# Gate and up projections of a feed-forward block as seven block products instead of eight, with the inner layer in four groups

### What does this kernel compute?

```python
def swiglu(h, w_gu, w_down):
    gate, up = jnp.split(h @ w_gu, 2, axis=-1)
    return (jax.nn.silu(gate) * up) @ w_down

def trunk_layer(x, mod, p, ctx):
    shift, scale, gate = mod[:, :, :, 0], mod[:, :, :, 1], mod[:, :, :, 2]
    h = modulate(x, shift[:, :, 0], scale[:, :, 0])
    x = layer_norm(ALPHA * x + 0.5 * gate[:, :, 0] * swiglu(h, p['ffn_w_gu'][0], p['ffn_w_down'][0]),
                   p['ln_g'][0], p['ln_b'][0])
    h = modulate(x, shift[:, :, 1], scale[:, :, 1])
    u, state = token_mixing(h, p, ctx)
    x = layer_norm(ALPHA * x + gate[:, :, 1] * u, p['ln_g'][1], p['ln_b'][1])
    h = modulate(x, shift[:, :, 2], scale[:, :, 2])
    x = layer_norm(ALPHA * x + 0.5 * gate[:, :, 2] * swiglu(h, p['ffn_w_gu'][1], p['ffn_w_down'][1]),
                   p['ln_g'][2], p['ln_b'][2])
    return x, state
```

### Which lines change?

From the fifth gate/up job of each block on (18 of 22), gate and up of both token halves are treated as a 2x2 block product. The weight tile has blocks by gate or up and by even or odd feature tile; the activations have blocks by token half and by even or odd feature tile. Seven block products replace the eight: each has 4 feature tiles and 3 split products, 12 matmuls, so 84 in a job. VectorE makes four sums of weight blocks in each job (512 columns each) and five sums of results (320 columns each), and once for each block four sums of activation blocks; the sums are split into high and low like the rest, so a job splits 7 weight blocks of 512 columns (3584) where it split one raw tile of 2048 columns before. The inner layer is in four groups of 6, 6, 5 and 5 tiles instead of two of 11: 32 down jobs of 36 or 30 matmuls in place of 16 of 66. Scaling of the residual moves into the down jobs of the first group. The loops of the gate/up jobs are written out. Most of the constants are loaded once a layer, after the first layer norm's variance, into a space that the feed-forward blocks otherwise use.

```diff
-FG = FT // 2
-GROUP_JOBS = FG + KT_M
-FFN_JOBS = 2 * GROUP_JOBS
 HALF = TOK // 2
+PAIRS = KT_M // 2
+GROUPS, FG, PLAIN = (6, 6, 5, 5), 6, 4
...
+def ffn_jobs():
+    jobs, counts, seen = [], dict(gate=0, fast=0, single=0, down=0), 0
+    for g, size in enumerate(GROUPS):
+        for i in range(size):
+            kind = "plain" if len(jobs) < PLAIN else "fast"
+            jobs.append(dict(kind=kind, g=g, i=i, c=len(jobs) % 2 if kind == "plain" else 0, hid=counts["gate"], single=counts["single"], fast=counts["fast"]))
+            counts["gate"] += 1
+            counts["single" if kind == "plain" else "fast"] += 1
+        for m in range(KT_M):
+            jobs.append(dict(kind="down", g=g, m=m, size=size, hid=counts["gate"], single=counts["single"], down=counts["down"], fast=counts["fast"]))
+            counts["single"] += 1
+            counts["down"] += 1
+    return jobs, counts
+JOBS, N_OF = ffn_jobs()
+FFN_JOBS = len(JOBS)
...
+        WHI = [w_split[:, 0:RAW], w_split[:, 5 * 2 * PAIRS * P:5 * 2 * PAIRS * P + RAW]]
+        WLO = [raw_split[:, i * RAW:(i + 1) * RAW] for i in range(2)]
+        WQH, WQL = (w_split[:, i * 7 * PAIRS * P:(i + 1) * 7 * PAIRS * P].rearrange("p (s j c) -> p s j c", s=7, j=PAIRS) for i in range(2))
+        THI, TLO = (x[:].rearrange("p (q j t) -> p q j t", q=4, j=PAIRS) for x in (t_hi, t_lo))
+        DHI, DLO = ([x.rearrange("p (j e) t -> p j e t", e=2)[:, 0:3, 0, HALF:HALF + 2 * P],
+                     w_split[:, at:at + 6 * P].rearrange("p (j t) -> p j t", j=3)]
+                    for x, at in ((HHI, 5 * RAW // 2), (HLO, 5 * RAW // 2 + 6 * P)))
...
+        WSUM = arena[:, 0:2 * PAIRS * P].rearrange("p (s j c) -> p s j c", s=2, j=PAIRS)
+        TSUM = arena[:, 3072 + 4 * PAIRS * HALF:3072 + 8 * PAIRS * HALF].rearrange("p (q j t) -> p q j t", q=4, j=PAIRS)
...
+                            before = JOBS[n - 2]
+                            if before["kind"] == "plain":
+                                sp.wait_ge(s["f_done"], b["f_done"] + before["single"] + 1)
+                            elif before["kind"] == "fast":
+                                sp.wait_ge(s["wq_lo"], b["wq_lo"] + 4 * before["fast"] + 4)
                             else:
-                                sp.wait_ge(mod_row, mod_at[l, 15] + 1)
+                                sp.wait_ge(s["w_lo"], b["w_lo"] + before["single"] + 1)
+                            if jb["kind"] != "down":
+                                fill_raw(l, sub, n % 2, jb["hid"] * P)
...
+                    def seventh(par, bank, w, xhi, xlo, fresh):
+                        out = banks[:, 4 * par + bank, 0:HALF]
+                        for j in range(PAIRS):
+                            mm(out, WQL[:, w, j], xhi[:, j], start=fresh and j == 0, stop=False, skip_group_check=True)
+                            mm(out, WQH[:, w, j], xlo[:, j], start=False, stop=False, skip_group_check=True)
+                            ins = mm(out, WQH[:, w, j], xhi[:, j], start=False, stop=j == PAIRS - 1, skip_group_check=True)
+                        ins.then_inc(s["m_done"], 1)
+                    def fast_gate_up(par, fast):
+                        h = lambda x, e, t: x.rearrange("p (j e) t -> p j e t", e=2)[:, :, e, t * HALF:(t + 1) * HALF]
+                        pe.wait_ge(s["wq_lo"], b["wq_lo"] + 4 * fast + 1)
+                        seventh(par, 0, 0, h(HHI, 0, 0), h(HLO, 0, 0), True)
+                        if fast == 0:
+                            pe.wait_ge(s["h_lo"], b["h_lo"] + KT_M + PAIRS)
+                        pe.wait_ge(s["wq_lo"], b["wq_lo"] + 4 * fast + 2)
+                        seventh(par, 1, 1, THI[:, 2], TLO[:, 2], True)
+                        seventh(par, 2, 2, THI[:, 0], TLO[:, 0], True)
+                        pe.wait_ge(s["wq_lo"], b["wq_lo"] + 4 * fast + 3)
+                        seventh(par, 3, 4, THI[:, 1], TLO[:, 1], True)
+                        pe.wait_ge(s["wq_lo"], b["wq_lo"] + 4 * fast + 4)
+                        pe.wait_ge(s["m1_copied"], b["m1_copied"] + fast + 1)
+                        seventh(par, 0, 5, h(HHI, 1, 0), h(HLO, 1, 0), False)
+                        pe.wait_ge(s["c_made"], b["c_made"] + 5 * fast + X5)
+                        seventh(par, 2, 3, h(HHI, 1, 1), h(HLO, 1, 1), False)
+                        pe.wait_ge(s["c_made"], b["c_made"] + 5 * fast + C22)
+                        seventh(par, 3, 6, THI[:, 3], TLO[:, 3], False)
...
+                    def first_part_hi(n):
+                        fast = JOBS[n]["fast"]
+                        act.wait_ge(raw_loaded[n % 2], b["raw_loaded"] + 32 * (n // 2 + 1))
+                        if JOBS[n - 1]["kind"] == "fast":
+                            act.wait_ge(s["m_done"], b["m_done"] + 7 * (fast - 1) + 1)
+                        else:
+                            act.wait_ge(s["f_done"], b["f_done"] + JOBS[n]["single"] - 1)
+                        f(WQH[:, 0], RAWQ[n % 2][:, 0, :, 0]).then_inc(s["wq_hi"], 1)
+                    def sums_hi(n):
+                        act.wait_ge(s["s_made"], b["s_made"] + 4 * JOBS[n]["fast"] + 2)
+                        f(WQH[:, 1:3], WSUM).then_inc(s["wq_hi"], 1)
+                    def rest_hi(n):
+                        fast = JOBS[n]["fast"]
+                        if JOBS[n - 1]["kind"] == "fast":
+                            act.wait_ge(s["m_done"], b["m_done"] + 7 * (fast - 1) + 6)
+                        else:
+                            act.wait_ge(s["f_done"], b["f_done"] + JOBS[n]["single"])
+                        act.wait_ge(s["s_made"], b["s_made"] + 4 * fast + 4)
+                        f(WQH[:, 3:5], RAWQ[n % 2][:, :, :, 0]).then_inc(s["wq_hi"], 1)
+                        act.wait_ge(s["m_done"], b["m_done"] + 7 * fast)
+                        f(WQH[:, 5:7], RAWQ[n % 2][:, :, :, 1]).then_inc(s["wq_hi"], 1)
+                    def tile_pair(j):
+                        if j:
+                            act.wait_ge(s["t_made"], b["t_made"] + j)
+                        for e in range(2):
+                            m = 2 * j + e
+                            for g, (_, t0, n) in enumerate(SEGS):
+                                ins = f(HX[:, e, t0:t0 + n], X[:, m, t0:t0 + n], ACT.Identity, scale=scale[:, m, g:g + 1], bias=shift[:, m, g:g + 1])
+                        ins.then_inc(s["hx_ready"], 1)
+                    def token_sums_hi(j):
+                        act.wait_ge(s["t_made"], b["t_made"] + j + 1)
+                        f(THI[:, :, j], TSUM[:, :, j]).then_inc(s["h_hi"], 1)
...
+                            f(SQS[:, 0:HALF], banks[:, 4 * (n % 2), 0:HALF]).then_inc(s["m1_copied"], 1)
+                        if ahead == "fast":
+                            first_part_hi(n + 1)
+                            if n == 3:
+                                token_sums_hi(3)
+                            sums_hi(n + 1)
...
+                            act.wait_ge(s["m_done"], b["m_done"] + 7 * fast + 5)
+                            act.wait_ge(s["hid_lo"], b["hid_lo"] + JOBS[n]["hid"])
+                            f(GATE[:, 0, 0:HALF], banks[:, 4 * (n % 2), 0:HALF], ACT.Silu)
+                            act.wait_ge(s["c_made"], b["c_made"] + 5 * fast + C12)
+                            f(GATE[:, 0, HALF:TOK], GATE[:, 0, HALF:TOK], ACT.Silu).then_inc(s["gated"], 1)
...
+                    def s1(n):
+                        r = RAWQ[n % 2]
+                        if JOBS[n - 1]["kind"] == "fast":
+                            dve.wait_ge(s["m_done"], b["m_done"] + 7 * (JOBS[n]["fast"] - 1) + 3)
+                        v.tensor_tensor(WSUM[:, 1], r[:, 1, :, 0], r[:, 1, :, 1], ALU.add).then_inc(s["s_made"], 1)
+                    def s2_s3(n):
+                        r = RAWQ[n % 2]
+                        dve.wait_ge(s["s_made"], b["s_made"] + 4 * JOBS[n]["fast"] + 1)
+                        v.tensor_tensor(WSUM[:, 0], WSUM[:, 1], r[:, 0, :, 0], ALU.subtract).then_inc(s["s_made"], 1)
+                        v.tensor_tensor(r[:, 1, :, 0], r[:, 0, :, 0], r[:, 1, :, 0], ALU.subtract).then_inc(s["s_made"], 1)
+                    def s4(n):
+                        r = RAWQ[n % 2]
+                        dve.wait_ge(s["s_made"], b["s_made"] + 4 * JOBS[n]["fast"] + 3)
+                        v.tensor_tensor(r[:, 0, :, 0], r[:, 0, :, 1], WSUM[:, 0], ALU.subtract).then_inc(s["s_made"], 1)
+                    def token_sums(j):
+                        dve.wait_ge(s["hx_ready"], b["hx_ready"] + j + 1)
+                        link(v.tensor_tensor(TSUM[:, 0:2, j], HX[:, :, HALF:TOK], HX[:, 0].rearrange("p (h t) -> p h t", h=2), ALU.subtract))
+                        link(v.tensor_tensor(TSUM[:, 2, j], HX[:, 1, HALF:TOK], TSUM[:, 0, j], ALU.subtract))
+                        v.tensor_tensor(TSUM[:, 3, j], HX[:, 1, 0:HALF], TSUM[:, 2, j], ALU.subtract).then_inc(s["t_made"], 1)
+                    def token_sums_lo(j):
```

(168 more changed lines are left out.)

443 lines of the change are left out of this document (203 added, 240 removed).

### What did one profiled run look like?

The page is one execution under the profiler, slowest core; times in us unless marked ns, Lnnn a source line. Parts: engine busy times, 40 slices in busy tenths (PEclk is TensorE's granted clock), DMA queues, the critical chain, the costliest instruction groups (busy, mean ns, idle before and its releaser), DMA issues.

```text
span 3018.7 us, 47220 instructions
## 1 busy us (share of the span) xinstructions
PE 2909.7 (96%) x20433; PEld 2630.1 (87%) x20433; DVE 1318.1 (44%) x1898; ACT 922.2 (31%) x1286; POOL 32.3 (1%) x32
## 2 busy tenths in 40 slices
PE   6999999998999999999999999999999999999997
PEld 6999999676757899999989999987776688999997
DVE  3223225445766722322552322364366765223236
ACT  3222222423455422122242222233235534222223
POOL 0000000000000000000000000001000000000000
PEclk9999999999999999999999999999999999999998
DMA  8323234113220422322532232331131213223221
GB/s 297 88 62 85 72 105 151 37 39 94 90 91 14 123 66 60 95 69 85 160 122 70 68 84 77 116 113 56 28 125 52 84 29 112 69 68 86 77 58 54
DMA packets 359740, 259.07 MB, mean 86 GB/s; under 512 B 27232, under 2 KB 310180, under 8 KB 359460
## 3 DMA queue, kind: packets, MB, share of 16 engines
q1 hardware_dynamic: 359588, 256.85, 28.2%
HBM read 253.25 MB, written 3.57 MB: 85 GB/s over the span
## 4 chain that ended last, share of the span: by engine, by line
PE 90%; DVE 5%; ACT 1%; issue 1%; SPq 1%; DMA 1%; DVEq 0%; ACTq 0%; PEldq 0%
PE banks L758 59%; PE banks L668 12%; PE banks L1298 4%; PE banks L615 1%; PE banks L1240 1%; PE banks L894 1%; PE banks L1278 1%; PE banks L1066 1%; PE banks L1261 1%; DVE x_res L1953 1%; PE banks L1233 1%; DMA w_slots<-in_ffn_w_gu 1%; DVE x_res L1977 1%; PE banks L960 1%; PE banks L945 1%
## 5 line engine op out<-in xcount | busy, mean ns | idle before, releaser
L758 PE MATMUL banks<-h_hi,w_split 128*128 128x320 f32 x5312 | 1170.8, 309 | 2.2 <-DVE mod L1763 2.2
L758 PEld LDWEIGHTS banks<-h_hi,w_split 128*128 128x128 f32 x5312 | 889.0, 188 | 2.9 <-issue 2.9
L758 PE MATMUL banks<-h_lo,w_split 128*128 128x320 f32 x2656 | 820.7, 309 | 0.0
L758 PE MATMUL banks<-hid_hi,w_split 128*128 128x320 f32 x2816 | 624.0, 309 | 0.1
L1815 DVE TENSOR_TENSOR w_split<-w_slots,w_split 128x2048 fp32r<-128x2048 f32 x152 | 348.4, 2292 | 429.9 <-ACT w_split L1342 429.7
L1342 ACT ACTIVATE arena<-banks 128x640 f32<-128x640 f32 (+8 forms) x336 | 170.8, 536 | 1186.5 <-PE banks L758 886.6
L758 PEld LDWEIGHTS banks<-h_lo,w_split 128*128 128x128 f32 x2656 | 498.6, 188 | 0.0
L758 PEld LDWEIGHTS banks<-hid_hi,w_split 128*128 128x128 f32 x2816 | 471.9, 188 | 1.7 <-issue 1.2
L1342 ACT ACTIVATE w_split<-w_slots 128x2048 fp32r<-128x2048 f32 (+1 forms) x164 | 302.4, 1846 | 435.4 <-PE banks L758 397.0
L758 PE MATMUL banks<-hid_lo,w_split 128*128 128x320 f32 x1408 | 435.1, 309 | 0.0
L1897 DVE TENSOR_TENSOR arena<-arena,banks 128x640 f32<-128x640 f32 x88 | 72.2, 820 | 748.6 <-ACT arena L1342 748.5
(11 more groups left out here) (282 smaller groups left out, 2672.7 us busy)
## 6 DMA issues: line engine op xcount, KB each, us to landing
w_slots<-in_ffn_w_gu SPq DMA_DIRECT2D x176, 512.0 KB, 5.1
arena<-in_w_mod SPq DMA_DIRECT2D x14, 2048.0 KB, 12.0
w_slots<-in_ffn_w_down SPq DMA_DIRECT2D x64, 384.0 KB, 3.3
w_slots<-in_ffn_w_down SPq DMA_DIRECT2D x64, 320.0 KB, 4.0
h_mod<-in_w_mod SPq DMA_DIRECT2D x8, 2048.0 KB, 8.1
w_slots<-in_w_mod SPq DMA_DIRECT2D x8, 2048.0 KB, 8.6
mixed<-in_w_mod SPq DMA_DIRECT2D x6, 2048.0 KB, 9.3
w_slots<-in_w_in SPq DMA_DIRECT2D x6, 2048.0 KB, 8.0
```

The lines of the kernel that those rows point to most:

```text
L758: ins = mm(banks[:, b0 + hf, 0:HALF], w[:, k, :], x[:, k, t], start=w is wlo and k == 0, stop=w is whi and x is hi and k == kt - 1, skip_g ...
```

### What were the times without the change?

| | |
|---|---|
| time, median of three runs | 3021.15 us |
| the profiled execution | 3020.45 us, span 3018.7 us |
| TensorE (matmul) busy | 2909.7 us, 96% of the span |
| VectorE busy | 1318.1 us, 44% |
| ScalarE busy | 922.2 us, 31% |
| granted TensorE clock | 0.991 of full |
| DMA | 259.07 MB, mean 86 GB/s |
| chain that ended last | TensorE 90%, of which the feed-forward matmuls (L758) 59%; VectorE 5% |

### Faster or slower?

Faster: a run takes 3.0% less time than it did.

The kernel after takes 2929.13 us (median of four runs, 2927.29 to 2931.24), the kernel before 3021.13 us. The ratio is 0.9696, with a 95% interval of 0.9679 to 0.9712: faster by 92 us. The forecast was 2924 us, between 2898 and 2965.

A forecast was written before the change was run, and what follows sets the result against it. The prediction took TensorE to bound the feed-forward blocks. From 3021 us it took 127 for saved matmuls, added 22 for the eighth down jobs' waits and 8 for slips and turns: 2924 us, between 2898 and 2965.

The forecast's parts named there:

- 864 matmuls at 146.8 ns, all on the path: Gate/up jobs: 12 matmuls fewer in each of 18 jobs in four blocks, saving 126.8 us if VectorE keeps up.
- VectorE keeps up: New gate/up job: 11.3 us of VectorE splits and sums beside 12.3 us of TensorE matmuls, margin about 1 us.
- the estimate: VectorE instructions in feed-forward blocks: about 0.15 us plus 1.05 ns a column, giving 11.3 us for a new job.
- The eighth down job waits for VectorE: Last group of each block: down jobs shrink to 4.4 us beside 10.7 us on VectorE; about 5.5 us lost, 22 in four.
- 8 us in all for small slips and the turns between groups: Whole kernel: a charge of 8 us added for small slips and for the turns between groups.
- the term of 4.4 us: Last group of each block: a down job with 30 matmuls was taken to last 4.4 us, against 9.7 before.
- The other side: New jobs: VectorE runs 2.1 us over the 12.3 us slot, 72 jobs return 151 us, ending near 3067; slower 0.04.

### Why was the prediction right, and which term was too small?

The measured outcome is 92 us less (3021.1 to 2929.1 us) because 864 matmuls fewer run, each 146.7 ns of an unbroken stream: 126.7 us. 33 us of it are given back, nearly all behind the fifth down job of the last group of each block. There VectorE centres the residual for the layer norm, and the eighth down job waits until it is done. The forecast, 2924 us, was right in its mechanism. That it came within 5 us is in part luck: the wait was put 3 us too high, and the lump of 8 us for everything else, for which no row had been read, about 6 us too low.

- *864 matmuls at 146.8 ns, all on the path: 127 us.* Right. In the kernel after a turn through six new jobs and eight down jobs takes 116.16 us for 792 matmuls, 146.7 ns each, with no wait of TensorE in the list.
- *VectorE keeps up, 11.3 us of work in a gate/up job of 12.3.* Right in kind, somewhat high: it idles for 0.73 and 1.27 us in such a job, so it works 10.3 us. Instructions run back to back overlap a little in the records, and a sum of 320 columns took 479 to 488 ns, where the estimate had 0.5 us. (One row that the estimate was said to fit, 545 ns for 320 columns, belongs to another operation and lies 0.06 us off it; no term used it.) The Trainium skill (VectorE: DVE Perf Modes, section "The TRN2 errata") gives (N + 151) / 0.96 ns for a float32 `tensor_tensor` of N columns, 691 ns at 512; the trace has 682 to 691.
- *The eighth down job waits for VectorE, 22 us in four blocks.* Right cause, and the gaps themselves are 4.5, 3.9, 4.5 and 6.0 us, 18.9 in sum. With the centring cut to 8 tokens of a tile the kernel took 2909.2 us, 20 less, while the same cut in the kernel before changed nothing (3021.3 us). The reason is the length of a down job: 9.7 us before, 4.4 after, beside 10.7 us of centring and squares. The eighth job needs the sixth's banks, so two jobs run beside this work. Before, VectorE was done with the sixth's sum 1.4 us before the eighth job began (512.64 and 514.03 us); after, TensorE stood waiting for it.
- *8 us in all for small slips and the turns between groups.* This term was too small, and its content was not named. A turn costs nothing where no wait is in the list, and a wait of 0.8 us for late down weights stands ahead of one job of block one. The rest held two things. First the clock: TensorE idles 4 to 6 us in the gap, the granted clock falls, to a mean of 0.73, 0.72, 0.60 and 0.66 in the eighth job, and that job took 6.2, 6.1, 7.3 and 6.7 us. With the seventh job computed twice, so that the gap was filled, the granted clock there was 1.00 and the job took 4.7 us in each block (the term of 4.4 us leaves out the run-in and the end); the clock costs the difference, 7.7 us in sum. Second, in the second block, VectorE's order of work: it stood 3.9 us for the next block's weights, whose DMA left behind 2 MB of modulation weights, and the finished eighth job waited 4.8 us for its sum into the residual.
- *Do the terms close?* Nearly, in sum, and less well by block. The readings give 18.9 + 7.7 + 4.8 = 31.4 of the 33.0 us. Taken away by edits, the loss is smaller: with the centring cut and the next block's weights split later, the blocks give back 27.1 us (1818.1 to 1791.0) and the kernel took 2898.0 us. 5.9 us over what the 864 matmuls promise (1785.1 us) stay, 3.8 of them in the second block.
- *The other side: a new job's VectorE work runs 2.1 us over its 12.3 us slot and gives everything back.* It didn't come: TensorE has no wait between 134 and 451 us of the kernel after, so each sum was done before its product was due, and the raw weights were there in time.

What stays open: how the 54 us divide that the blocks take over the kernel before when the four groups are kept with eight products (3082.7 us in all), beyond the last group and the turns that its trace names; what the last 3.8 us of the second block are made of, where the chain of waits still leads through the DMA of the next block's weights; and why the mixing stages move by up to 4 us from one profiled execution to another.

### What carries over to other kernels?

When jobs are made shorter, look for work on another engine that is tied to one job and doesn't shrink with it: 10.7 us of centring and squares was free while the two down jobs beside it took 9.7 us each, with 1.4 us to spare, and with jobs of 4.4 us it cost 20 us in three of four blocks, the clock included, and 4 us more in the remaining one once the next block's weights were out of its way. The trade of matmuls for VectorE sums paid in full here, with 10.3 us of VectorE's work in a TensorE job of 12.3 and each result made before it was due. And an engine that works in strict order should not be sent to wait for a far load (the next block's weights) ahead of a short result that the path wants now.

### What did the hardware show that was not expected?

A gap of 4.5 us in TensorE's work, between the seventh and the eighth down job of the first block and broken by a single transposition of 0.3 us, was followed by a lower clock. The timeline of TensorE behind it:

```profile
493.70 0.73 PE L870 MATMUL banks<-hid_hi,w_split 128*128 128x320 f32 x2
494.24 0.47 PE L870 MATMUL banks<-hid_lo,w_split 128*128 128x320 f32 x1
494.50 0.73 PE L870 MATMUL banks<-hid_hi,w_split 128*128 128x320 f32 x2
```

The first two lines hold three matmuls, from 493.70 to 494.50 us, 267 ns each where 147 is the rule; the mean granted clock of that job's stretch was 0.73, so part of it ran at 1.2 and the rest at 2.4 GHz. The other three blocks lost it likewise, at granted clocks of 0.72, 0.60 and 0.66; the eighth job took 1.4 to 2.7 us longer than its 4.7 us at full clock. The Trainium skill (TensorE: Matmul & The Clock Gate, section "What's actually happening") calls the throttled state the default, released by activity; the trace agrees, in that 30 useless matmuls in the gap of each block kept the clock at 1.00.
